# Products with the highs of new activations ahead of those with their remainders

### What does this kernel compute?

```python
# first block
proj  = rmsnorm(x, norm_attn) @ w_in
y_a   = gated_retention @ w_branch_ret
x     = x + mixed @ w_out          # mixed = sigmoid(ga) * y_a + sigmoid(gb) * y_b
# second block
proj  = rmsnorm_2(h, norm1_g) @ w_in_2
```

### What does the change do?

Four places are touched: the first unit of the first projection, of the retention branch, of the first output projection and of the second projection. In the first half of each, all products with the activations' highs are made for both parts `t`, waiting only for those highs, and after them all products with the remainders, waiting for `left_ready`. The transposes that stood between the two parts now stand between the two parts of the highs' products. The second half of each unit keeps the order of three. The number of matmuls, their shapes and the semaphores are the same.

```diff
+            def high_products(dst, high, other, start):
+                pe.matmul(dst, high[0], other[0], start=start, stop=False, skip_group_check=True)
+                return pe.matmul(dst, high[1], other[1], start=False, stop=False, skip_group_check=True)
+            def low_product(dst, wide, narrow):
+                return pe.matmul(dst, wide, narrow, start=False, stop=False, skip_group_check=True)
...
+            def high_low_products(j, half, between, product, left):
+                high, low = left
+                for t in range(TT):
+                    if between is not None and t == 1:
+                        between()
+                    for c in range(KH):
+                        if t == 0:
+                            high(half * KH + c)
+                        product(j, t, half * KH + c, c, t + c == 0, False, highs=True)
+                for t in range(TT):
+                    for c in range(KH):
+                        if t == 0 and c % 2 == 0:
+                            low(half * KH + c)
+                        mm = product(j, t, half * KH + c, c, False, False, lows=True)
+                return mm
...
+                    if isinstance(left, tuple) and half == 0:
+                        high_low_products(j, half, between, product, left).then_inc(slot_used, release[half])
+                        continue
...
+            def high_at(copied, at):
+                return lambda kc: pe.wait_ge(copied, at + kc // 2 + 1)
+            def raw_high_at(k):
+                return lambda kc: pe.wait_ge(n_hi, KC * k + kc + 1)
...
             def first_unit():
...
+                pe.wait_ge(first_lo, 1)
+                for t in range(TT):
+                    if t == 1:
+                        pe.wait_ge(x_in[1], 16 * TT)
+                        turns(0, 2)
+                        turns(0, 3)
+                    for c in range(KH):
+                        if t == 0:
+                            pe.wait_ge(n_hi, c + 1)
+                            if c == 2:
+                                pe.wait_ge(lo_ready[0], 1)
+                        high_products(dst(t), (left(hhi, c, t), left(hhi, c, t)), (right(whi, 0, c), right(wlo, 0, c)), t + c == 0)
+                for t in range(TT):
+                    for c in range(KH):
+                        if t == 0 and c % 2 == 0:
+                            pe.wait_ge(left_ready, LEFT["in1"] + c // 2 + 1)
+                        mm = low_product(dst(t), left(hlo, c, t), right(whi, 0, c))
+                mm.then_inc(slot_used, 1)
...
-                            left=None if u else left_at(LEFT["ret"]))
+                            left=None if u else (high_at(t_copied, 0), left_at(LEFT["ret"])))
...
-                    out_unit(H, 0, u, (o_used, u - 1) if u >= 2 else None, left=None if u else left_at(LEFT["mix"]))
+                    out_unit(H, 0, u, (o_used, u - 1) if u >= 2 else None, left=None if u else (high_at(t_copied, 4), left_at(LEFT["mix"])))
...
-                            columns(FIRST["in2"], 0, None, left=left_at(LEFT["in2"]), between=right_turns2)
+                            columns(FIRST["in2"], 0, None, left=(raw_high_at(2), left_at(LEFT["in2"])), between=right_turns2)
```

More of the change, by code:

```diff
@@ L599, in unit_products @@
                             if left is not None and t == 0 and c % 2 == 0:
-                                left(half * KH + c)
+                                (left[1] if isinstance(left, tuple) else left)(half * KH + c)
                             mm = product(j, t, half * KH + c, c, half + t + c == 0, half == halves - 1 and c == KH - 1)
@@ L609, in natural, with product @@
             def natural(lhs, i, u, free, parts=(0, 1), left=None, between=None, halves=HALVES, release=(1, 1)):
-                def product(j, t, kc, c, start, stop):
-                    return split_product(bank(4 + u % 2, t * SC, (t + 1) * SC), [l[:, kc, t * P:(t + 1) * P] for l in lhs],
-                                         [w[:, j, c * SC:(c + 1) * SC] for w in (whi, wlo)], start, stop)
+                def product(j, t, kc, c, start, stop, highs=False, lows=False):
+                    dst = bank(4 + u % 2, t * SC, (t + 1) * SC)
+                    left = [l[:, kc, t * P:(t + 1) * P] for l in lhs]
+                    right = [w[:, j, c * SC:(c + 1) * SC] for w in (whi, wlo)]
+                    if highs:
+                        return high_products(dst, (left[0], left[0]), right, start)
+                    if lows:
+                        return low_product(dst, left[1], right[0])
+                    return split_product(dst, left, right, start, stop)
@@ L615, in natural, with product @@
                 unit_products(i, u, free, left, parts, between, product, halves, release)
             def columns(i, u, free, parts=(0, 1), left=None, between=None):
[L619 to L622, removed]
+                def product(j, t, kc, c, start, stop, highs=False, lows=False):
+                    dst = bank(4 + u % 2, t * S, (t + 1) * S)
+                    wide = [w[:, j, c * SC + t * P:c * SC + (t + 1) * P] for w in (whi, wlo)]
+                    if highs:
+                        return high_products(dst, wide, (hhi[:, kc, :], hhi[:, kc, :]), start)
+                    if lows:
+                        return low_product(dst, wide[0], hlo[:, kc, :])
+                    return split_product(dst, wide, (hhi[:, kc, :], hlo[:, kc, :]), start, stop)
@@ L624, in columns, with dst @@
                 unit_products(i, u, free, left, parts, between, product)
             def first_unit():
[L628 to L643, removed]
+                def dst(t):
+                    return bank(4, t * SC, (t + 1) * SC)
@@ new lines, in left, with right @@
+                def left(h, kc, t):
+                    return h[:, kc, t * P:(t + 1) * P]
+                def right(w, half, c):
+                    return w[:, half, c * SC:(c + 1) * SC]
+                pe.wait_ge(first_lo, 1)
[10 more added lines that the diff above has]
+                        high_products(dst(t), (left(hhi, c, t), left(hhi, c, t)), (right(whi, 0, c), right(wlo, 0, c)), t + c == 0)
@@ new lines, in first_unit @@
+                for t in range(TT):
[4 more added lines that the diff above has]
+                mm.then_inc(slot_used, 1)
+                pe.wait_ge(first_lo, 2)
+                for t in range(TT):
+                    for c in range(KH):
+                        kc = KH + c
+                        if t == 0 and c == 2:
+                            pe.wait_ge(lo_ready[1], 1)
+                        if t == 0 and c % 2 == 0:
+                            pe.wait_ge(left_ready, LEFT["in1"] + kc // 2 + 1)
+                        mm = split_product(dst(t), (left(hhi, kc, t), left(hlo, kc, t)), (right(whi, 1, c), right(wlo, 1, c)),
+                                           False, c == KH - 1)
```

### What did one profiled run look like?

How to read it: one execution, slowest core, us unless ns; L and a number is a source line. 1 busy time by engine, 2 the same in 40 slices (tenths; PEclk the granted TensorE clock), 3 DMA queues, 4 the chain that set the end, 5 groups by cost and what they waited for, 6 DMA issues and landing times.

```text
span 2070.1 us, 41310 instructions
## 1 busy us (share of the span) xinstructions
PE 2040.0 (99%) x15346; PEld 1871.3 (90%) x15346; DVE 1204.1 (58%) x2062; ACT 1005.1 (49%) x1317; POOL 1417.4 (68%) x592
## 2 busy tenths in 40 slices
PE   8999999999999999999999999999999999999998
PEld 8998999999999988888888899999999998888886
DVE  4247359921555699963337547990255579994333
ACT  5567555454444444444446565445444444444443
POOL 6655778888777777754447456888877777774442
PEclk9999999999999999999999999999999999999999
DMA  7433445555554545465555334555545445555553
GB/s 272 153 124 111 154 162 175 182 172 187 169 169 166 172 165 170 172 222 191 189 184 174 100 117 161 178 182 181 180 164 171 166 169 171 172 172 182 186 183 132
DMA packets 96259, 351.99 MB, mean 170 GB/s; under 512 B 11072, under 2 KB 11328, under 8 KB 95808
## 3 DMA queue, kind: packets, MB, share of 16 engines
q1 hardware_dynamic: 95184, 345.92, 49.5%
q10 hardware_dynamic: 1008, 5.13, 0.7%
HBM read 349.96 MB, written 1.05 MB: 170 GB/s over the span
## 4 chain that ended last, share of the span: by engine, by line
PE 96%; DVE 2%; DMA 1%; issue 0%; ACT 0%; SPq 0%; POOL 0%; DVEq 0%; ACTq 0%
PE ps L584 30%; PE ps L585 29%; PE ps L586 29%; PE ps L912 3%; DMA ring<-in_weights 1%; PE ps L808 1%; PE ps L896 1%; DVE act L1628 0%; PE ps L561 0%; PE ps L728 0%; DVE act L1646 0%; PE ps L708 0%; PE ps L688 0%; PE ps L717 0%; DVE act L1659 0%
## 5 line engine op out<-in xcount | busy, mean ns | idle before, releaser
L527 POOL TENSOR_TENSOR wlo<-ring,whi 128x1024 fp32r<-128x1024 f32 x584 | 1409.0, 2417 | 620.7 <-ACT whi L1238 470.0
L1238 ACT ACTIVATE whi<-ring 128x1024 fp32r<-128x1024 f32 x536 | 566.5, 1060 | 821.4 <-PE ps L586 817.8
L584 PE MATMUL ps<-hhi,whi 128*128 128x256 f32 x2176 | 619.3, 285 | 1.7 <-DVE hlo L1414 1.7
L585 PE MATMUL ps<-hlo,whi 128*128 128x256 f32 x2176 | 615.7, 283 | 0.0
L586 PE MATMUL ps<-hhi,wlo 128*128 128x256 f32 x2176 | 615.5, 283 | 0.0
L584 PEld LDWEIGHTS ps<-hhi,whi 128*128 128x128 f32 x2176 | 417.5, 192 | 3.0 <-issue 3.0
L585 PEld LDWEIGHTS ps<-hlo,whi 128*128 128x128 f32 x2176 | 417.7, 192 | 0.0
L586 PEld LDWEIGHTS ps<-hhi,wlo 128*128 128x128 f32 x2176 | 417.5, 192 | 0.0
L584 PE MATMUL ps<-whi,shi 128*128 128x512 f32 x1024 | 408.5, 399 | 0.0
L586 PE MATMUL ps<-whi,slo 128*128 128x512 f32 x1024 | 406.0, 396 | 0.0
L585 PE MATMUL ps<-wlo,shi 128*128 128x512 f32 x1024 | 405.9, 396 | 0.0
(11 more groups left out here) (271 smaller groups left out, 2403.3 us busy)
## 6 DMA issues: line engine op xcount, KB each, us to landing
ring<-in_weights SPq DMA_DIRECT2D x651, 512.0 KB, 3.2
act<-in_const SPq DMA_DIRECT2D x1, 2752.0 KB, 13.4
act<-in_const ACTq DMA_DIRECT2D x1, 2372.0 KB, 9.5
xres<-in_x SPq DMA_DIRECT2D x4, 256.0 KB, 4.4
act<-in_keys ACTq DMA_DIRECT2D x1, 1024.0 KB, 4.9
out<-act ACTq DMA_DIRECT2D x2, 512.0 KB, 2.6
ring<-in_weights SPq DMA_DIRECT2D x2, 256.0 KB, 4.3
act<-in_fgain ACTq DMA_DIRECT2D x1, 512.0 KB, 3.4
```

The lines of the kernel that those rows point to most:

```text
L527: pool.tensor_tensor(wlo[:, j, :], ring[:, j, :], whi[:, j, :].bitcast(F32), ALU.subtract)\
L584: pe.matmul(dst, wide[0], narrow[0], start=start, stop=False, skip_group_check=True)
L585: pe.matmul(dst, wide[0], narrow[1], start=False, stop=False, skip_group_check=True)
L1238: eng.activation(whi[:, j, :], ring[:, j, :], ACT.Copy).then_inc(hi_ready[j], 1)
```

### What were the times without the change?

| what | value |
|---|---|
| time, median of 3 | 2070.87 us |
| the profiled execution's own time | 2071.93 us |
| its span | 2070.1 us |
| TensorE matmul busy | 2040.0 us (99%), 15346 instructions |
| VectorE, ScalarE, GpSimd busy | 1204.1, 1005.1, 1417.4 us |
| TensorE's share of the chain that ended last | 96% |
| granted TensorE clock, whole span | 0.996 |
| granted TensorE clock, 196 to 220 us | 0.86 |
| mean matmul of three in a split product, 128x256 | 283 to 285 ns |

### Did it help?

The edit hardly moved the run time (-0.21%).

The changed kernel takes 2065.82 us (median of 12 runs, 2064.89 to 2068.24) against 2071.01 us for the kernel before in the same series: a ratio of 0.9979, with a 95% interval of 0.997 to 0.9988. The profiled execution took 2067.96 us.

A forecast was written before the change was run, and what follows sets the result against it. TensorE was taken to bound the kernel, 2040 of 2070.1 us busy. Subtracting waits for remainders, 2070.9 - 1.7 (second projection) - 0.7 (retention branch and output projection) = 2068.5 us, range 2067.0 to 2070.4 in 8 of 10 cases.

The forecast's parts named there:

- the two lines of waits for remainders: TensorE's waits for remainders: 2.9 us behind the scaled highs and 0.7 us behind the plain ones, twice each.
- the first unit wins nothing: First unit of the first projection: 1.2 us of removed wait lost, as the third unit starts at 25.10 behind a late slot.
- it can win no more than TensorE's waits: Whole kernel: the gain is capped by TensorE's waits for remainders, 2.9 us and 0.7 us.
- the 2.4 us of the forecast: Gain reaching the end: 1.7 us at the second projection, 0.7 us at retention branch and output projection together.
- its range: Whole kernel's time: 2067.0 to 2070.4 us in 8 of 10 cases, around 2068.5 us.
- The way to slower: Recurrence: longest wait grows from 2.3 to 4.0 us, clock falls, costing 3.4 us, giving 2071.9 us; chance of slower 0.03.

The follow-up runs named there:

- the filled run: Kernel before plus 28 unread transposes in TensorE's 3.6 us wait for the last head near 197 us: 2066.55 us, ratio 0.9984.
- the kernel with both fillers: Kernel before plus 28 unread transposes in the wait near 197 us and 14 in that near 1130 us: 2066.29 us (11 runs).

### Why the direction was right and the size wrong

**The main cause.** The kernel is faster because TensorE no longer stands still for the remainders of new activations in three units: the first of the second projection (2.1 us), of the retention branch (0.7 to 0.9) and of the first output projection (0.4), 3.3 to 3.5 us in all. With two unrelated waits filled with transposes that nothing reads, so that the granted clock is 1.00 (2.4 GHz) from the retention branch to the last matmul, the trace of the changed kernel takes 3.5 us less over that part, and those three units hold 3.45 us of it. With the change in these three units alone, and the old first unit, the kernel took 2066.67 us against 2070.84.

**Right: the places, and that the gain reaches the end.** The forecast had the two lines of waits for remainders vanish, and they did; what follows is released by TensorE itself, and the stretches between the changed units took the same time before and after, to 0.2 us where the clock was the same.

**Right: the first unit wins nothing.** The forecast held that an earlier first product would only wait longer for a load of weights that the change does not move. Its first product came 1.4 us earlier, at 7.09 us, TensorE then waited 1.0 us for GpSimd, and the third unit started at 24.89 us instead of 25.10, behind a slot that lands near 21.4 us. With this place changed alone the kernel took 2069.89 us against 2070.84, a ratio of 0.9998 with an interval across 1. The 0.2 us at the start is not shown to be a gain of the change: among traces of unchanged and changed first units the slot landed anywhere from 21.17 to 21.71 us, and its landing goes back to a load issued at 3.56 us, ahead of the first product of either kernel.

**Wrong: "it can win no more than TensorE's waits".** The forecast took the price of a stop from its idle time in the list of waits: 1.66 us in the second projection, and 0.7 us (0.49 and 0.20) for the retention branch and the first output projection together. That step was too small by 0.9 us. Idle time counts from the end of a record, but where TensorE does not stop, the next matmul starts before that end. At a stop this overlap is lost as well. Here is the start of the retention branch, before:

```profile
210.19 1.91 PE L577 MATMUL ps<-ident,act 128*128 128x128 f32 x16
212.59 0.35 PE L584 MATMUL ps<-whi,hhi 128*128 128x256 f32 x1 [0.49 <-DVE hlo L1447]
212.79 0.28 PE L585 MATMUL ps<-wlo,hhi 128*128 128x256 f32 x1
```

and after:

```profile
209.67 1.91 PE L577 MATMUL ps<-ident,act 128*128 128x128 f32 x16
211.34 0.35 PE L583 MATMUL ps<-whi,hhi 128*128 128x256 f32 x1
211.54 0.28 PE L584 MATMUL ps<-wlo,hhi 128*128 128x256 f32 x1
```

From the transposes (L577) to the first product it was 2.40 us and is 1.67: 0.73 us for a wait of 0.49. The missing 0.24 us is the overlap: the record of the transposes lasts 1.91 us, and the product now starts after 1.67. The start of the output projection, before:

```profile
248.99 1.97 PE L577 MATMUL ps<-ident,act 128*128 128x128 f32 x16 [1.61 <-DVE act L1568]
251.15 0.35 PE L584 MATMUL ps<-whi,hhi 128*128 128x256 f32 x1 [0.20 <-DVE hlo L1447]
```

and after:

```profile
247.73 1.97 PE L577 MATMUL ps<-ident,act 128*128 128x128 f32 x16 [1.61 <-DVE act L1637]
249.45 0.36 PE L583 MATMUL ps<-whi,hhi 128*128 128x256 f32 x1
```

There a wait of 0.20 us was worth 0.44 (2.16 to 1.72). In the second projection the wait of 1.66 us was worth 1.83 up to its first product; the second product came 0.19 us behind that, and comes 0.12 us behind it now. A second stop of 0.22 us, hidden under the record before it, stood in no list. So each of the three listed stops cost about 0.24 us more than its idle time, and with that 0.22 us it makes 0.9 us, which brings the 2.4 us of the forecast to 3.3. The Trainium skill ("TensorE: Matmul & The Clock Gate", Part 2, step DRAIN) says that a matmul isn't done when its last column has entered the array, since that column must still travel through all rows. Records of 0.28 us against a start each 0.12 us fit with it, but the profile models where a matmul ends, so that it is the starts that give the price.

**Wrong: a range that held the clock as fixed.** The forecast took the one profile of before, with its clock, for every run. In the profiles of both kernels the clock fell to 1.2 GHz in two places, after a wait of 3.6 us near 197 us and in the second block's recurrence near 1130 us, where TensorE waits about 2 us. How long it stayed down changes from trace to trace: from 200 to 207 us it was 0.51 in the profile of before, 0.57 in that of the changed kernel, 0.60 with the first unit changed alone, 0.76 with the other three, and 1.00 once the wait was filled. From the end of that wait to the retention branch it took 9.37, 9.06, 8.93, 8.14 and 6.65 us in the same order, so this fall costs up to 2.7 us. Seven of 12 runs of the changed kernel had a mean clock of 0.998, of the 43 runs of before beside the experiments 14. With its stops priced from start to start the forecast would have been some 2067.5 us, inside its range; what took the median from there below the range is for the most part the clock. Against runs of before at the same mean clock (0.996 and 0.998) the changed kernel's lie 3.8 and 4.3 us lower. So the clock is 0.9 to 1.4 us of the 5.2 us between the medians and the three units are 3.3 to 3.5 us. What is left, 0.3 to 1.0 us, stays open, as a thousandth of mean clock is 2 us here and the measure coarse. Whether the change itself makes the higher clock likelier stays open too. It left the wait at 3.6 us, the three units alone had 0.998 in three of 11 runs and the first unit alone in four of 11, so chance in 12 runs is the nearer reading. The Trainium skill ("TensorE: Matmul & The Clock Gate", Part 1) says of the slow matmuls at a kernel's start that their number varies between runs of one kernel. The falls here lie in mid-program, and vary too: 28 runs of the unchanged kernel had mean clocks from 0.996 to 0.998.

**The way to slower did not come about.** The forecast feared that the longest wait for the recurrence would grow from 2.3 to 4.0 us and cost 3.4 us through the clock. It is 2.2 us after: VectorE's chain there moved with the projection, which ended 3.8 us earlier (1101.23 to 1097.42), as did the copy ahead of the wait (1129.52 to 1125.70). The clock from 1130 to 1142 us was 0.86 in both profiles. The fall near 200 us, from which the 3.4 us were taken, cost 2.7 us by the filled run.

### What carries over to other kernels?

Price a stop of TensorE from start to start, against the rate of the matmuls around it: the idle time in a list of waits was short by about 0.24 us a stop here, and a stop of 0.22 us was not listed at all. Where remainders trail the highs, the products with the highs are work to do first, and the gain is kept if what follows waits for TensorE; at the start of this kernel it waited for a transfer, and 1.4 us bought nothing. Before a change of some microseconds is judged, see whether the clock falls in waits that it does not touch: two fillers of useless transposes took the unchanged kernel from 2071.12 to 2066.29 us, more than the change, and let the change be read from traces at one clock.

### What did the runs show of the hardware that was not expected?

- Useless work in a wait pays. 28 transposes in the 3.6 us wait near 197 us kept the granted clock at 1.00 and took 2.7 us off the stretch behind it (9.37 to 6.65 us), though they feed nothing.
- A wait of only about 2 us, in a stretch with other shorter ones, was followed by the lower clock in some traces: from 1130 to 1142 us it was 0.86 in three profiles and 1.00 in others, and the stretch around it took about 133 us with the fall and 131.5 to 131.7 us without. One profile at full clock, the kernel before with one filler, took 130.4 us there: there VectorE's scans of that stretch took 3.53 and 9.99 us, in two groups of four, where the profile before shows 9.94 and 1.36; whether that is worth the 1.2 us was not tried, nor whether it is what parts the two groups of runs of the kernel with both fillers (2065.47 to 2066.32 and 2067.61 to 2067.82 us).
- The landing of the same weight slot moved between 21.17 and 21.71 us from trace to trace, and shifted all that followed. Its own load took 9.5 us from issue to landing in all eight traces; what moved is its issue. The issue waited for VectorE, and VectorE for a load issued at 3.56 us. Both loads in the chain that ended last (start, us taken), before and then after:

```profile
3.56 6.92 DMA ring<-in_weights
11.97 9.52 DMA ring<-in_weights
```

```profile
3.56 6.74 DMA ring<-in_weights
11.79 9.49 DMA ring<-in_weights
```
